# Order of the embedding and gate halves on TensorE in the last stage of a decoder layer

### What does this kernel compute?

```python
u = rms_norm(x, ln2) @ w_u
x = x + jnp.square(jax.nn.relu(u)) @ w_d
x = x + jax.nn.sigmoid(x @ w_pg) * (ple.astype(x.dtype) @ w_pl)
...
y_prompt = rms_norm(xp, lnf_g)
```

### Which lines change?

The embedding halves of a tile are both issued ahead of both gate halves. In the turn of t = 1 the down projection of tile 1 is issued ahead of the transposes of tile 0; in all other turns the transposes stay ahead. The banks stay as they were: gate halves in banks 0 and 2, embedding halves in 1 and 3. ScalarE's copy of `x2T` now waits for the last gate half of the tile whose buffer it takes, since that is the last reader in the new order.

```diff
--- before.py
+++ after.py
@@ -1040,7 +1040,17 @@
         held.setdefault(7, ())
         nd = 0
         ng = 0
+        turn["d"] = 0
+
+        def last_down(t):
+            if t < 17:
+                for hf in range(2):
+                    pe_down(7, t, hf, 4 + turn["d"] % 3)
+                    turn["d"] += 1
+
         for t in range(18):
+            if t == 1:
+                last_down(1)
             if t >= 1:
                 rows = rows_of(t - 1)
                 pe.wait_ge(*at("x2b", t - 1))
@@ -1049,28 +1059,26 @@
                     ins = T.transpose(out=bankbf(7)[:, k * 128:k * 128 + rows], in_=x2b[(t - 1) % 2][0:rows, k * 128:(k + 1) * 128],
                                       identity=identb[0:rows, 0:rows])
                 ins.then_inc(*pe_fin("tr3", t - 1))
-            if t < 17:
-                for hf in range(2):
-                    pe_down(7, t, hf, 4 + nd % 3)
-                    nd += 1
+            if t != 1:
+                last_down(t)
             if t >= 1:
                 u = t - 1
                 rows = rows_of(u)
                 tok = slice(128 * u, 128 * u + rows)
                 xTv = x2T[u % 3].rearrange("p (k c) -> p k c", k=8)
                 for hf in range(2):
-                    b = ng % 4
-                    claim(b, ("sg", u, hf))
-                    bank_of["pg", u, hf] = b
-                    pe.wait_ge(*at("x2T", u))
-                    gemm(ps[0:rows, b, :], [(xTv[:, k, 0:rows], wpg[hf][:, k, :]) for k in range(8)]).then_inc(*pe_fin("pgp", u, hf))
-                    b = (ng + 1) % 4
-                    ng += 2
+                    b = 2 * hf + 1
                     claim(b, ("gm", u, hf))
                     bank_of["pl", u, hf] = b
                     pe.wait_ge(*at("pp"))
                     gemm(ps[0:rows, b, :], [(pT2[:, k, tok], wpl[:, k, 512 * hf:512 * (hf + 1)])
                                             for k in range(2)]).then_inc(*pe_fin("plp", u, hf))
+                for hf in range(2):
+                    b = 2 * hf
+                    claim(b, ("sg", u, hf))
+                    bank_of["pg", u, hf] = b
+                    pe.wait_ge(*at("x2T", u))
+                    gemm(ps[0:rows, b, :], [(xTv[:, k, 0:rows], wpg[hf][:, k, :]) for k in range(8)]).then_inc(*pe_fin("pgp", u, hf))
 
     def pe_down(j, t, hf, b):
         rows = rows_of(t)
@@ -1313,7 +1321,7 @@
                 rows = rows_of(t - 1)
                 act.wait_ge(*at("tr3", t - 1))
                 if t >= 4:
-                    act.wait_ge(*at("plp", t - 4, 1))
+                    act.wait_ge(*at("pgp", t - 4, 1))
                 A.copy(out=x2T[(t - 1) % 3].rearrange("p (k c) -> p k c", k=8)[:, :, 0:rows],
                        in_=bankbf(7).rearrange("p (k c) -> p k c", k=8)[:, :, 0:rows]).then_inc(*act_fin("x2T", t - 1))
             if t < 17:
```

### What does the profiler show before the change?

The page is one execution under the profiler, slowest core; times in us unless marked ns, Lnnn a source line. Parts: engine busy times, 40 slices in busy tenths (PEclk is TensorE's granted clock), DMA queues, the critical chain, the costliest instruction groups (busy, mean ns, idle before and its releaser), DMA issues.

```text
span 1523.2 us, 26454 instructions; the slowest of 8 cores (1513.5 to 1523.2 us)
## 1 busy us (share of the span) xinstructions
PE 1438.5 (94%) x8919; PEld 772.2 (51%) x8919; DVE 825.4 (54%) x1585; ACT 592.7 (39%) x1293; POOL 277.9 (18%) x339
## 2 busy tenths in 40 slices
PE   5999988999789999999999989999999999999997
PEld 2445655666555544445555545554454454454443
DVE  2224436767654465554434336546656656657776
ACT  4554334655345556664222224431121121121664
POOL 2111124244213335452000011100000000000111
PEclk9999998999799999998999999999999999999999
DMA  9542261441652125106321044659989999960112
GB/s 215 139 97 87 84 131 47 78 72 40 117 122 66 45 52 118 36 25 146 69 56 28 1 111 125 106 89 172 159 151 163 172 156 164 174 138 31 70 70 84
DMA packets 51386, 152.67 MB, mean 100 GB/s; under 512 B 5620, under 2 KB 27001, under 8 KB 46136
## 3 DMA queue, kind: packets, MB, share of 16 engines
q0 software_dynamic: 8352, 43.52, 19.5%
q10 hardware_dynamic: 1540, 44.00, 14.8%
q1 hardware_dynamic: 41364, 63.47, 14.4%
HBM read 173.67 MB, written 64.81 MB: 157 GB/s over the span
## 4 chain that ended last, share of the span: by engine, by line
PE 84%; DMA 5%; DVE 3%; issue 3%; ACT 3%; POOL 1%; SPq 1%; DVEq 0%; ACTq 0%; POOLq 0%
PE psum L286 76%; DMA smk<-ks 2%; DMA xu<-x 2%; DMA kp<-kvst 1%; PE psum L700 1%; DMA xr<-x 1%; PE psum L643 1%; ACT x2T L1317 1%; PE psum L841 1%; PE psum L734 1%; PE psum L669 1%; ACT jk L1307 1%; PE psum L774 1%; PE psum L816 0%; PE psum L998 0%
## 5 line engine op out<-in xcount | busy, mean ns | idle before, releaser
L286 PE MATMUL psum<-wm,rT 128*128 128x512 bf16 (+1 forms) x1088 | 239.4, 379 | 0.1
L286 PE MATMUL psum<-h2T,wm 128*128 128x411 bf16 (+1 forms) x1280 | 224.3, 337 | 1.1 <-ACT h2T L1273 1.1
L1698 DVE TENSOR_TENSOR xb<-psum,xb 128x512 f32<-128x512 f32 (+1 forms) x272 | 185.7, 689 | 43.2 <-DVE xb L1698 26.6
L1296 ACT ACTIVATE rl<-psum 128x411 f32<-128x411 f32 (+1 forms) x160 | 82.0, 513 | 317.5 <-PE psum L286 317.4
L286 PE MATMUL psum<-wr,hT 128*128 128x512 bf16 x768 | 189.2, 395 | 0.4 <-DVE rt L1764 0.4
L286 PEld LDWEIGHTS psum<-h2T,wm 128*128 128x128 bf16 x1280 | 123.9, 97 | 101.0 <-issue 3.7
L286 PEld LDWEIGHTS psum<-wm,rT 128*128 128x128 bf16 (+1 forms) x1088 | 104.2, 97 | 126.5 <-issue 3.9
L1707 DVE TENSOR_TENSOR rT<-psum,rl 128x411 bf16<-128x411 f32 (+1 forms) x160 | 93.7, 586 | 132.4 <-ACT rl L1296 132.4
L286 PE MATMUL psum<-hT,wqk 128*128 128x512 bf16 x640 | 151.6, 382 | 0.1
L286 PE MATMUL psum<-hT,t1w 128*128 128x411 bf16 (+1 forms) x640 | 119.8, 341 | 0.0
L286 PEld LDWEIGHTS psum<-wr,hT 128*128 128x128 bf16 x768 | 73.5, 102 | 81.2 <-issue 11.6
(11 more groups left out here) (225 smaller groups left out, 1977.2 us busy)
## 6 DMA issues: line engine op xcount, KB each, us to landing
ks<-ck ACTq DMA_DIRECT2D x16, 1023.5 KB, 38.4
vs<-cv ACTq DMA_DIRECT2D x16, 1023.5 KB, 32.7
wm<-w_up POOLq DMA_DIRECT2D x8, 1024.0 KB, 41.2
wm<-w_dn POOLq DMA_DIRECT2D x8, 1024.0 KB, 29.9
y<-xb SPq DMA_DIRECT2D x16, 512.0 KB, 2.7
kt<-rk SPq DMA_DIRECT2D x17, 432.0 KB, 3.6
xr<-x SPq DMA_DIRECT2D x14, 512.0 KB, 3.6
wr<-w_ret POOLq DMA_DIRECT2D x6, 1024.0 KB, 13.1
```

The source lines that it names most:

```text
L286: ins = T.matmul(out, lhsT=l, rhs=r, start=(i == 0), stop=(i == n - 1))
L1296: A.activation(out=rl[nu % 4][:, 0:w], in_=ps[:, nu % 4, 0:w], func=AF.Relu).then_inc(*act_up("rl", j, fi, bi))
L1698: V.tensor_tensor(out=xv, in0=ps[0:rows, bank_of["dn", j, t, hf], :], in1=xv, op=ALU.add).then_inc(*dve_dn("dadd", j, t, hf))
```

### How fast was the old version?

| | before |
|---|---|
| median of the runs | 1525.14 us (1521.93 to 1697.28, 3 runs) |
| profiled execution | 1524.23 us, span of the slowest core 1523.2 us |
| spans of the 8 cores | 1513.5 to 1523.2 us |
| granted clock of TensorE, by core | 0.971 to 0.976 |
| PE busy over the span | 1438.5 us (94%) |
| DVE / ACT / POOL busy | 825.4 / 592.7 / 277.9 us |
| last stage, 1412 to 1502 us: PE / DVE / ACT busy of 90 us | 86.77 / 67.33 / 54.45 us, granted clock 1.00 |

### What happened to the run time?

Change in run time: -0.42%.

| | before | after |
|---|---|---|
| median | 1523.22 us (22 runs) | 1514.82 us (22 runs) |
| ratio after to before | | 0.9958, 95% interval 0.9944 to 0.9973 |
| spans of the 8 cores in the profiled execution | 1513.5 to 1523.2 us | 1505.4 to 1514.4 us |
| from the first transposes of the stage to the end of the span, all 8 cores | 123.9 to 125.7 us | 117.7 us |

The kernel is faster by 0.42%, about 6.4 us (4.1 to 8.5 us by the interval, which also holds the 8.4 us between the medians). Some executions lay in a slower state of the chip; they count in the medians, but not in the ratio.

A forecast was written before the change was run, and what follows sets the result against it. The last stage was taken as bound by TensorE, with short waits for ScalarE's copy. Savings of 5.5 us (turns), 1.2 (start) and about 0.4 less a give-back (end), summed to about 6.7 us, gave 1518.5 us, between 1514 and 1522.5 us.

The forecast's parts named there:

- Main cause: Between two tiles' gates in the last stage: TensorE's 4.34 us of work against a 4.72 us chain through ScalarE makes it wait.
- The body of the stage: 13 turns of the last stage: both embedding halves fill the gap, turns take about 6.49 us, 13 x 0.42 = 5.5 us saved.
- The margin of 0.04 us: Each turn: 4.76 us of work against 4.72 us of chain; if half the turns still wait, 3 us of gain are lost.
- The start: First transposes: second tile's down projection fills most of the 2.1 us wait, embedding halves the copy's latency; about 1.2 us saved.
- The end: Last gate half no longer has an embedding half ahead of it: about 0.4 us saved, less what the tighter end gives back.
- The sum: Whole last stage: savings in the 13 turns, at the start and at the end, about 6.7 us or 0.4%.
- The feared reverse: Last stage: VectorE and ScalarE fall behind, TensorE waits 0.5 us more each turn, 17 x 0.5, about 1533 us; still within 2%.

### Why was the prediction right?

"The stage" is here the time from the first transposes of the last stage to the end of the span on one core, and a turn goes from the start of one tile's transposes to the start of the next tile's. There are 16 turns between the 17 tiles, numbered 0 to 16; the body of the stage is turns 3 to 15.

**Main cause.** Between the last gate half of one tile and the first gate half of the next, ScalarE has a chain of work: the sigmoid of that half, the square of an earlier tile, and the copy of the transposed tile that the next gate reads. In the kernel before it looks like this; the gate half starts at 1416.91 us and the next gate at 1421.63 us:

```profile
1418.96 0.60 ACT L1332 ACTIVATE si<-psum 128x512 f32<-128x512 f32 x1 [1.61 <-PE psum L286]
...
1419.45 1.05 ACT L1307 ACTIVATE jk<-xb 128x1024 bf16<-128x1024 f32 x1
...
1420.49 1.00 ACT L1317 COPY x2T<-psum 128x1024 bf16<-128x1024 bf16 x1
```

From the start of the last gate half it took 4.72 us until the next gate could start, and TensorE had 4.34 us of other work. So each turn was about 0.4 us too long. Both embedding projections, which depend on nothing recent, now stand in that gap and make the work 4.76 us; the turns fell from 6.88 to 6.49 us on all eight cores. With the order of the halves alone the stage took 118.84 us against 123.98 us before: 5.1 of the 6.3 us.

**What shows that it is ScalarE's chain, and not the order as such.** With TensorE's program as before and only the 1.1 us square moved behind the copy, the turns were 6.49 us too. With both gate halves ahead of both embedding halves they were 6.49 us as well. The kernel before agrees: in its first two turns ScalarE has no square yet (the first starts at 1412.57 us), and the second of them, with the old order, took 6.49 us on every core. In the changed kernel the chain is as long as it was: from the start of the last gate half (1419.77 us, worked out as 1418.04 plus 8 matmuls of 0.216) to 0.14 us behind the end of the copy (1424.34 us), the time that a waiting gate takes to start, it is 4.71 us, and the next gate starts at 1424.53 us. So the change made nothing faster on ScalarE; it gave TensorE work to do meanwhile. All these edits reach the same floor, which is TensorE's own work: 0.45 us of transposes and 28 matmuls in 6.04 us, 0.216 us each at a granted clock of 1.00, the 2.4 GHz level. By the Trainium skill, "TensorE: Matmul & The Clock Gate", section "Back-to-back issue gap", the isolated gap from one matmul of N columns to the next at that level is N/2.4 + 2.5 ns, which is 215.8 ns for 512 columns; the trace agrees with 6.04 us / 28 = 215.7 ns. The same section puts a stream of weight loads and 512-column matmuls at about 131 ns for each; this trace, which is such a stream, does not show that, and the 215.7 ns decide.

**The body of the stage: right, size 0.4 us high.** The forecast was 13 turns at 0.42 us, 5.5 us; they gave 5.06 us (89.68 to 84.62 us). Of the difference, 0.16 us was an error of reading: the end of the stretch was taken from the chain of waits (1502.04 us) and its start from the timeline (1412.20 us), while the timeline has the same transposes at 1501.88 us. The rest is one turn, the fifteenth, that didn't reach the floor: 6.74 us.

**The margin of 0.04 us was thin but held.** In 12 turns of 13 the work covered the chain. In the fifteenth turn a sigmoid starts about 0.3 us late, on every core and in every kernel of this study. Before, the turn took 7.17 us instead of 6.88, all 0.29 us of the lateness; after, 6.74 us instead of 6.49, that is 0.25 us, the lateness less the 0.04 us of margin. With the square moved, ScalarE idles 0.22 us ahead of the copy of an ordinary turn, and the copy ends 0.47 us before its gate, where 0.14 us is enough; there the fifteenth turn took 6.49 us. Why that sigmoid is late, no run here shows.

**The start: right.** Forecast 1.2 us, measured 1.19 us (12.98 to 11.79 us for two turns). Its two halves need each other: issuing the second tile's down projection first, alone, gave 0.33 us, since 1.25 us of the wait for the cast came back as a wait for the copy; the order of the halves alone gave nothing there (12.98 us for two turns, as before); both together gave 117.68 us for the stage against 118.84 us with the order alone, 1.2 us.

**The end: the step that missed.** The forecast was 0.4 us, because the last gate half no longer has an embedding half ahead of it, less something that a tighter end gives back; that was neither named nor priced, and the sum of 6.7 us leaves nothing for the end. Measured were 0.05 us from the transposes of tile 15 to the end of the span (21.32 to 21.27 us). That the sum fits here is luck, since the prediction did not say what takes the 0.4 us away. The last tile shows it; before, its transposes and its first gate half were

```profile
1508.85 0.35 PE L1049 MATMUL psum<-identb,x2b 4*128 4x4 bf16 x8
...
1510.49 1.89 PE L286 MATMUL psum<-wm,x2T 128*4 128x512 bf16 x8 [1.29 <-ACT x2T L1317]
```

and after the change they start at 1499.91 and 1502.17 us. The forecast gain is there: the second gate half follows the first by 1.73 instead of 2.16 us. But the first starts 0.62 us later after the transposes (2.26 against 1.64 us). Of this, 0.42 us is the copy it reads, which ends 1.92 instead of 1.50 us after the start of the transposes. ScalarE's chain begins when the last gate half of tile 15 ends; before, an embedding half of 0.43 us stood between that and the transposes. Without it the transposes come earlier, but the copy does not, and after the last transposes there is no down projection to fill the time. The remaining 0.20 us is a wait for a PSUM bank: the second embedding half of the last tile waited 1.0 us for VectorE, which still read its bank for tile 15, and the gate behind it started 0.34 instead of 0.14 us after its copy. The last tile so lost 0.14 us to the end of the span, and the turn before it gained 0.19 us (6.97 to 6.78 us). With the gates first and the embedding halves last there is no such wait for a bank, and from the transposes of tile 15 to the end it took 20.70 us; but its first turn was 0.87 us longer, and its whole stage took about 118.0 us, 0.3 us more than the changed kernel's.

**The sum.** The stage gave 6.30 us against the forecast 6.7 us, the ratio 0.42% or 6.4 us. The forecast of 1518.5 us was counted from a median of 1525.14 us over three runs; over 22 runs that median is 1523.22 us, and 1.9 of the 3.7 us between forecast and measured time come from this. The rest lies within the interval of the ratio. The feared reverse, VectorE and ScalarE falling behind in the tighter turn, did not come: they were busy 62.05 and 49.84 of 78 us in the body of the stage after, beside TensorE's 78.00.

### What carries over to other kernels?

When the busiest engine shows a short wait that repeats every turn, lay its own work between two uses of the awaited result beside the length of the other engine's chain, both from the timeline. Then either move work that depends on nothing recent into that gap, or take something out of the chain that isn't needed there. In the body of this stage both end at the same floor of 6.49 us a turn, so there one leaves nothing to gain for the other except margin: the chain shortened by 1.1 us absorbed a late instruction that the filled gap, with 0.04 us to spare, did not. Both together were not run. In the first and last turns the two differ, so sum these on their own: the filler gave nothing at the start by itself, 1.19 us there together with the down projection moved ahead, and 0.05 us at the end; the shorter chain gave nothing at the start and 1.1 us at the end, where TensorE has too little work left to cover the chain.

### What did the runs show of the hardware that was not expected?

The 2.1 us wait ahead of the first transposes cost more than itself on some cores. In the kernel before, three cores (1, 4, 5) took 8.1 us for the first turn instead of 6.49 us. Core 5 and core 3 of the kernel before, at the same place in their programs (us; PE, PEld, DVE, ACT and POOL busy; granted clock, DMA share, GB/s):

```profile
1386.00:1387.90 1.90, 0.05 (x1) 0.08 (x2) 0.57 (x1) 1.05 (x1) 0.00 (x0) 0.99 0.00 0
1387.90:1390.90 3.00, 3.00 (x14) 1.60 (x15) 0.16 (x1) 1.01 (x1) 0.00 (x0) 0.50 0.00 0
```

```profile
1397.10:1399.20 2.10, 0.00 (x0) 0.01 (x1) 0.69 (x1) 1.04 (x1) 0.00 (x0) 1.00 0.00 0
1399.20:1402.20 3.00, 2.98 (x20) 1.64 (x21) 1.16 (x2) 1.01 (x1) 0.00 (x0) 1.00 0.00 0
```

After the same idle stretch, core 5 came back at a granted clock of 0.50 (the 1.2 GHz level) and core 3 at 1.00. It cost core 5 1.65 us (8.14 against 6.49 us). In the three kernels that keep the 2.1 us wait, 6 of 24 cores show the longer first turn (three before, one with the order of the halves alone, two with the square moved); in the three that have only 0.4 us of it, none of 24. So, as far as one profiled execution of each kernel shows, the down projection that was moved ahead of the first transposes also takes away a chance of 1.65 us on any one core; on the slowest core of the profiled execution before it had not struck, so that it is no part of the 6.30 us. By the Trainium skill, "TensorE: Matmul & The Clock Gate", section "Part 1: The HAM clock gate", the monitor that sets this clock works by a free-running window, and how many matmuls the same kernel runs at the lower level depends on its phase when the kernel starts. That equal waits struck some cores and not others agrees with it; the phase itself, no run here shows.
